# Output stores taken out of the last residual step of a fused encoder layer, and the last tile's moved to SyncE

## The edit

The store is no longer part of `DX`. A new item `SY` carries it, which the list places after the next `DX` or the next `U`, whichever comes first, so that GpSimd takes the next row block's power before it waits for the sums of this one. The stores of the last tile are issued by SyncE, each as two halves of 512 columns with a semaphore for each half; the last `SY` comes behind `HO`, the store of `nh_p`, in the list, and the one before it ahead of `HO`. Beside that some semaphores are merged.

```diff
+def place_stores(items, NT):
+    out, due = [], []
+    for it in items:
+        out.append(it)
+        if it[0] == "DX":
+            due.append(("SY",) + it[1:])
+        if due and (it[0] == "DX" and len(due) > 1 or it[0] in ("U", "H")):
+            out.append(due.pop(0))
+    return out + due
...
     out.append(("HO",))
-    return out
+    return place_stores(out, NT)
...
-    nk_dma = [sem(f"nk_dma{h}") for h in range(4)]
+    nk_dma = sem("nk_dma")
...
-                h.scalar_tensor_tensor(x0, src, stat_of(t)[0:P, 60 + j:61 + j], x0, ALU.mult, ALU.add)
+                h.scalar_tensor_tensor(x0, src, stat_of(t)[0:P, 60 + j:61 + j], x0, ALU.mult, ALU.add).then_inc(
+                    S["d_x0"], 1)
...
-                q.wait_ge(S["d_x"], no(*it))
+            elif k == "SY" and it[1] < NT:
+                t, j = it[1], it[2]
+                q.wait_ge(S["d_x"], no("DX", t, j))
                 if t == 0:
                     h.dma_start(out=ys_d, in_=xs_sb[:, :]).then_inc(S["st_ys"], 16)
                 else:
...
+            elif k == "SY" and it[1] == NT:
+                t, j = it[1], it[2]
+                r0 = (t - 1) * TT + j * 128
+                for half, done in enumerate(("d_x0", "d_x")):
+                    cols = slice(512 * half, 512 * half + 512)
+                    q.wait_ge(S[done], no("DX", t, j))
+                    h.dma_start(out=y_d[r0:r0 + 128, cols], in_=x_of(t, j)[:, cols]).then_inc(S["st_last"], 16)
...
-        for t in range(max(NT - 2, 1), NT + 1):
+        for t in range(max(NT - 2, 1), NT):
             for j in range(4):
                 q.wait_ge(st_y[t % 3][j], 16 * x_turn(t))
+        q.wait_ge(S["st_last"], 128)
```

More of the change, by code:

```diff
@@ L642, in build_program @@
              "f_full", "f_sq", "f_evac", "f_e", "f_rstd", "f_x", "g_full", "g_evac", "u_full", "u_hm",
-             "d_full", "d_sq", "d_evac", "d_ss", "d_rstd", "d_x", "fold_full", "fold_evac", "ws", "ufp_done",
-             "hist_zero", "gain", "bcl", "ld_vec", "ld_id", "ld_wp", "ld_bs", "ld_gain", "ld_bc", "ld_xs", "ld_cpool",
-             "ld_sh", "wt_full", "wt_evac", "st_misc", "st_ys"]
+             "d_full", "d_sq", "d_evac", "d_ss", "d_rstd", "d_x", "d_x0", "fold_full", "fold_evac", "ws", "ufp_done",
+             "gain", "bcl", "ld_vec", "ld_id", "ld_wp", "ld_gain", "ld_bc", "ld_xs", "ld_hist",
+             "ld_sh", "wt_full", "wt_evac", "st_misc", "st_ys", "st_last"]
     S = {n: sem(n) for n in names}
@@ L895, in tensor_program @@
                 q.wait_ge(S["wu_evac"], no("W", 0, "u", 0))
-                q.wait_ge(S["ld_cpool"], 32)
-                q.wait_ge(S["ld_bs"], 16)
+                q.wait_ge(S["ld_hist"], 48)
                 take(it)
@@ L929, in tensor_program @@
                 if dma2(t):
-                    for hd in range(4):
-                        q.wait_ge(nk_dma[hd], 16 * (t - 2))
+                    q.wait_ge(nk_dma, 64 * (t - 2))
                 else:
@@ L1285, in vector_program @@
                 if dma2(t - 1):
-                    q.wait_ge(nk_dma[hd], 16 * (t - 3))
+                    q.wait_ge(nk_dma, 64 * (t - 3))
                 h.reciprocal(tE2[:, 0:T], tE1[:, 0:T]).then_inc(S["gb_rec"], 1)
@@ L1421, in gpsimd_program @@
         h.dma_start(out=ident[:, :], in_=cid_d).then_inc(S["ld_id"], 16)
-        h.memset(hist, 0.0).then_inc(S["hist_zero"], 1)
+        h.memset(hist, 0.0)
         h.memset(mhalf, -0.5)
@@ L1472, in gpsimd_program @@
                         load_cast(n)
-                    q.wait_ge(S["hist_zero"], 1)
                     for c in range(2):
-                        h.dma_start(out=hist[32 * c + 17:32 * c + 32, :], in_=cpool_d[c]).then_inc(S["ld_cpool"], 16)
-                    h.dma_start(out=late(8, 1)[0:64, :], in_=cbs_d).then_inc(S["ld_bs"], 16)
+                        h.dma_start(out=hist[32 * c + 17:32 * c + 32, :], in_=cpool_d[c]).then_inc(S["ld_hist"], 16)
+                    h.dma_start(out=late(8, 1)[0:64, :], in_=cbs_d).then_inc(S["ld_hist"], 16)
             elif k == "N2S":
@@ L1564, in sync_program @@
                 q.wait_ge(S["p_full"], no(*p_item(t - 1, 3, 3)))
-                h.dma_start_transpose(out=nk[:, :, hd * 128:(hd + 1) * 128], in_=nkT_p[:, hd, :]).then_inc(nk_dma[hd], 16)
+                h.dma_start_transpose(out=nk[:, :, hd * 128:(hd + 1) * 128], in_=nkT_p[:, hd, :]).then_inc(nk_dma, 16)
             elif k == "TL" and dma2(it[1]):
```

## The computation

```python
def layer(x, pool_hist, n_valid, S0, g_pre_mix, w_in, ..., g_post_ffn):
    h = rmsnorm(x, g_pre_mix)
    z = h @ w_in
    u, zq, zf, zi, zg = jnp.split(z, ...)
    y_pool = pool_mix(concat(pool_hist, u), ...)           # trailing means
    S1, o = hgrn_run(S0, ...)                              # gated recurrence, 4 heads
    y_mix = concat(y_pool, rmsnorm(o, g_hg_norm) * silu(zg)) @ w_out
    x = x + rmsnorm(y_mix, g_post_mix)
    h2 = rmsnorm(x, g_pre_ffn)
    f = (silu(h2 @ w_gate) * (h2 @ w_up)) @ w_down
    x = x + rmsnorm(f, g_post_ffn)                         # this is stored
    return x, new_pool, S1
```

## Where the time went without the edit

| | |
|---|---|
| time, median of 3 runs | 2831.36 us (2830.67 to 2834.04) |
| span of the profiled execution, slowest core | 2828.7 us (cores 2823.9 to 2828.7) |
| its TensorE busy | 2756.0 us, 97% |
| VectorE, ScalarE, GpSimd busy | 59%, 36%, 18% |
| `y` stores (64, 512 KB) from GpSimd, median issue to landing | 8.9 us |
| the last two `y` stores, median issue to landing | 3.0 us |
| the last `y` store's packets move | about 2821.0 to 2822.3 us |
| `nh_p` store (256 KB) from SyncE: start, time of the issue, issue to landing | 2791.7, 0.39, 6.2 us |
| SyncE's wait in the closing barrier | 5.7 us |

### Profiler output for the unedited kernel

The page is one execution under the profiler, slowest core; times in us unless marked ns, Lnnn a source line. Parts: engine busy times, 40 slices in busy tenths (PEclk is TensorE's granted clock), DMA queues, the critical chain, the costliest instruction groups (busy, mean ns, idle before and its releaser), DMA issues.

```text
span 2828.7 us, 46552 instructions; the slowest of 8 cores (2823.9 to 2828.7 us)
## 1 busy us (share of the span) xinstructions
PE 2756.0 (97%) x15388; PEld 1275.2 (45%) x15388; DVE 1659.8 (59%) x2261; ACT 1015.1 (36%) x2273; POOL 497.2 (18%) x855
## 2 busy tenths in 40 slices
PE   6988999999999999999999999999999999999998
PEld 3444444444444444444444444444444444444443
DVE  5665556565656656665665765566565565655422
ACT  4734333333432333333343433333343333333211
POOL 3511111111111211112111121211111111111100
PEclk9999999999999999999999999999999999999999
DMA  9398797665767567576656666566575656655553
GB/s 186 123 199 185 182 241 200 199 194 161 227 170 225 170 182 211 164 229 161 219 168 185 217 173 223 163 214 188 159 230 176 220 165 197 193 160 197 160 179 116
DMA packets 255716, 531.20 MB, mean 188 GB/s; under 512 B 183919, under 2 KB 186829, under 8 KB 208250
## 3 DMA queue, kind: packets, MB, share of 16 engines
q1 hardware_dynamic: 242010, 467.40, 55.5%
q0 software_dynamic: 13472, 60.82, 9.2%
HBM read 452.83 MB, written 59.34 MB: 181 GB/s over the span
## 4 chain that ended last, share of the span: by engine, by line
PE 91%; DMA 3%; DVE 2%; issue 2%; ACT 1%; POOL 1%; DVEq 0%; SPq 0%; ACTq 0%; POOLq 0%
PE psum L1010 41%; PE psum L1024 21%; PE psum L878 11%; PE psum L995 8%; PE psum L884 7%; DMA xb<-x 1%; PE psum L941 1%; PE psum L966 1%; DMA wgu_s<-ring 1%; DMA ring<-w_in 1%; DMA ring<-w_down 1%; PE psum L924 1%; DVE fb L1287 0%; PE psum L952 0%; DMA early<-xs 0%
## 5 line engine op out<-in xcount | busy, mean ns | idle before, releaser
L1010 PE MATMUL psum<-actF,ring 128*128 128x512 bf16 x5568 | 1238.0, 380 | 10.9 <-DVE hT L1368 6.8
L1010 PEld LDWEIGHTS psum<-actF,ring 128*128 128x128 bf16 x5568 | 534.3, 98 | 638.3 <-issue 18.1
L1024 PE MATMUL psum<-ring,hT 128*128 128x512 bf16 x2816 | 635.6, 379 | 1.8 <-DVE fb L1384 1.8
L1368 DVE TENSOR_TENSOR hT<-sgate,psum 128x512 bf16<-128x512 bf16 x352 | 241.0, 685 | 412.8 <-PE psum L1010 404.2
L1024 PEld LDWEIGHTS psum<-ring,hT 128*128 128x128 bf16 x2816 | 274.7, 98 | 334.6 <-issue 5.4
L1175 ACT ACTIVATE sgate<-psum 128x512 bf16<-128x512 f32 (+1 forms) x374 | 213.1, 570 | 482.3 <-PE psum L1010 477.4
L878 PE MATMUL psum<-actT,ring 128*128 128x512 bf16 x1536 | 356.2, 381 | 3.3 <-DMA ring<-w_in 1.8
L1126 ACT ACTIVATE Sbf<-S 128x512 bf16<-128x512 f32 x256 | 161.0, 629 | 366.1 <-DVE S L1314 239.3
L1417 POOL TENSOR_SCALAR stat<-stat 128x1 f32<-128x1 f32 (+1 forms) x260 | 66.1, 254 | 1231.1 <-ACT junk L1134 684.0
L878 PEld LDWEIGHTS psum<-actT,ring 128*128 128x128 bf16 x1536 | 150.2, 98 | 185.2 <-issue 7.8
L884 PE MATMUL psum<-ring,actT 128*128 128x512 bf16 x960 | 220.6, 379 | 2.0 <-DMA ring<-w_in 2.0
(11 more groups left out here) (177 smaller groups left out, 2012.2 us busy)
## 6 DMA issues: line engine op xcount, KB each, us to landing
ring<-wgu_s SPq DMA_DIRECT2D x163, 1024.0 KB, 7.6
ring<-win_s SPq DMA_DIRECT2D x70, 1024.0 KB, 6.5
ring<-wdn_s SPq DMA_DIRECT2D x60, 1024.0 KB, 6.9
xb<-x SPq DMA_DIRECT2D x64, 512.0 KB, 10.9
y<-xb POOLq DMA_DIRECT2D x64, 512.0 KB, 8.9
ring<-wout_s SPq DMA_DIRECT2D x30, 1024.0 KB, 6.8
ring<-wdn_s SPq DMA_DIRECT2D x30, 768.0 KB, 5.9
ring<-w_gu POOLq DMA_DIRECT2D x11, 1024.0 KB, 16.6
```

Source lines behind the costliest of these rows:

```text
L1010: ins = h.matmul(bank(it)[:, 0:T], sv[:, 0 if k == "G" else 1, kc, lo:lo + 128], actF_of(t)[:, kc, 0:T], start=(kc == 0), stop=(kc == 7))
L1024: ins = h.matmul(bank(key)[0:P, :], hT_of(t)[:, fc, j * 128:j * 128 + P], sv[:, f, :], start=(fc == 0), stop=(fc == NFC - 1))
L1368: h.tensor_tensor(hT_of(t)[:, fc, 0:T], sgate[g % 2][:, 0:T], bank(it)[:, 0:T], ALU.mult).then_inc(S["u_hm"], 1)
```

## On the chip

New time over old: 0.9972, so close to no change.

The changed kernel takes 0.9972 of the time of the kernel before, with a 95% interval of 0.9964 to 0.998. Both were run 18 times, and the ratio is taken from the fast runs alone, 13 of the changed kernel's, as in the others the cores of a die ran at a lower granted clock. On 2831.36 us the ratio means 7.9 us less (5.7 to 10.2), or 2823.4 us. The medians over all 18 runs are 2825.65 and 2833.68 us. The forecast was 1.2 us less, 2830.2 us, so the measured time lies under the forecast range.

A forecast was written before the change was run, and what follows sets the result against it. The prediction took TensorE to bound the kernel, busy 2196.54 of 2200 us between 400 and 2600 us. With no change in the middle and 1.2 us less at the end, 2831.36 us became about 2830.2 us, range 2827.8 to 2832.8 us.

The forecast's parts named there:

- It lands [...] at 2823.0, and the closing barrier follows: At the end: GpSimd's last store lands at 2823.0, then the barrier; from SyncE about 2821.8, 1.2 us sooner.
- reckoned with 6.2 us to its landing: Near the end: the `nh_p` store leaves at about 2815, lands at 2821.2, no later than the last half.
- The power that it takes sooner feeds VectorE, and VectorE has room: Between 400 and 2600 us: GpSimd no longer waiting for the sums gives back at most 3.5 us, likely nothing.
- the sum: Whole kernel: 2831.36 us minus 1.2 us at the end, no change in the middle, about 2830.2 us.
- The way to slower: Over the kernel: later stores double SyncE's waits, 45 us more; a fifth reaching TensorE through weight loads gives about 2840 us.
- the slack that the forecast assumed: In the middle: SyncE waits 45.1 us for stores, yet TensorE hardly stands still, so its loads have slack; no change.

The follow-up runs named there:

- run 18: Not a label of one run: the changed kernel and the kernel before were each run 18 times; the changed kernel takes 0.9972 of the time before.

## Afterwards

### Why the prediction was wrong

The kernel became 0.28% faster (7.9 us, interval 5.7 to 10.2), where 1.2 us had been forecast. The main cause is that GpSimd was taken off two paths: 3.1 us at the end, where the kernel ends some 7.6 to 7.9 us after GpSimd's last instruction, and 3.1 us in the median at the hand-over, the start of the last cycle, where VectorE had waited 1.1 us a row block for GpSimd (2.7 us by that wait alone, 4.8 us on two cores where the granted clock had fallen behind it).

- **"It lands [...] at 2823.0, and the closing barrier follows": this step failed.** It put the last store's landing on the path and behind it a closing barrier of unchanged length, 5.7 us before. The trace of before has the DRAIN that closes GpSimd's queue from 2820.0 to 2828.5, and the span ends 0.2 us behind it, with SyncE through at 2823.0. The landing did come 1.4 us sooner behind the last matmul's start (7.4 to 6.0 us), close to the 1.2 us forecast, but that is not what was gained. The 256 KB store of `nh_p` from SyncE, reckoned with 6.2 us to its landing, took 2.6 to 2.7 us and landed at 2.2 us, far ahead of the last half. What was gained is that GpSimd's last instruction ahead of the DRAIN is now its last power, which ends 2.22 us behind the last matmul's start in place of 4.97: 2.75 us, and its closing takes 7.60 us from there in place of 7.91, another 0.31. The sum is the 3.06 us measured. With only the last tile's stores given back to GpSimd the end went from 10.06 to 13.07 us; with only a wait for the sums added to GpSimd, and no transfer, it went to 11.70 us; with whole stores from SyncE, which land 0.6 us later, it stayed at 10.06 us. The Trainium skill, page "VectorE: DVE Perf Modes", section "The DRAIN you can't avoid", says that the DRAINs of the runtime's preamble and postamble are a constant of about 12 ns on all five engines. The DRAIN here is another: by its line in the profile it belongs to the kernel's own closing block. SyncE's took 7 ns, and GpSimd's 7574 to 8502 ns in the profiled runs, so it cannot be priced as the runtime's.
- **"The power that it takes sooner feeds VectorE, and VectorE has room", so likely nothing is gained: this step failed too.** It was drawn from the mean of 400 to 2600 us, where it holds: TensorE's matmuls from 518 to 2661 us took 0.1 us less. It fails at the start of the last cycle, which lies outside that stretch. There is no projection of a next tile between the down products there, so the four row blocks follow each other as fast as VectorE and GpSimd can work them, and VectorE's next work is what TensorE waits for. The store's 0.6 us of issue and the wait for the sums stood ahead of the next power, so a block took 3.3 us in place of 2.4, 2.7 us over three blocks. TensorE's waits for VectorE there fell from 3.2 us in two to 0.6 us in one. With only the placing undone, each store directly behind its sums again, they were 3.2 us again.
- **The clock adds to it on some cores.** In the profiled run of before, TensorE's granted clock was at the half level of 1.2 GHz for 3.4 us on four of the eight cores (2 to 5). It fell there at 2702 to 2707 us, between 0.1 us ahead of and 0.7 us behind the end of the wait at the hand-over in which TensorE had stood still for 2.8 us. It fell on six of eight cores with the placing alone undone, and on none of the 32 cores of the four kernels with the new placing. On core 5 the granted clock's mean over 2706 to 2710 us was 0.61 before and 1.00 changed, and cores 3 and 5, where it fell, gained 4.8 us at the hand-over where cores 0, 1 and 6 gained 2.7.
- **The start was not in the sum.** At 380 to 388 us, between the first two tiles, the placing took away TensorE's waits for VectorE by the same mechanism: two, of 0.6 and 0.5 us, on core 0 before, none changed, and 1.0 and 0.5 us with only the placing undone. The matmuls' lead grew by 1.8 us there on each of the six cores. At about 421 us part of it was given back on some cores: ScalarE waits there for an `x` load to land, TensorE for ScalarE (2.2 us on core 0 of the changed kernel, nothing on core 0 before; but 2.3 and 2.7 us on core 7), and arriving sooner can mean only waiting longer. Net it is 0.7 us by the table, and 2.2 us with the first 518 us taken as one stretch (median 504.3 us before, 502.1 changed). That stretch has medians of 500.4 to 501.2 us in three more kernels with the new placing and 505.6 us with the placing undone, but the cores of one kernel lie 5 to 17 us apart in it. So a gain of a few us is likely the placing's, and its size is not shown.
- **The way to slower: its first half came, its second did not.** The stores that leave a row block later were to double SyncE's waits for them, and late weight loads were to hold back TensorE. The waits did nearly double: 20.3 us a core as the mean of the eight before, 38.8 us changed, 16.9 us with only the placing undone. The 45.1 us that the forecast read was core 7, which had the most. But TensorE's stretch of 518 to 2661 us took 2143.05 us, 2143.11 before, so none of it reached TensorE: there the slack that the forecast assumed was real.

The named shares add to 2.6 - 1.9 + 0.1 + 3.1 + 3.1 = 7.0 us by the table, or to 2.2 + 0.1 + 3.1 + 3.1 = 8.5 us with the start as one stretch. Both lie inside the interval of the measured 5.7 to 10.2 us.

### What to carry to other kernels

Before pricing the end of a kernel, see which engine's queue ends last, its closing DRAIN included: here a wait that kept GpSimd 1.67 us longer cost 1.64 us, while landings had 3 to 5.5 us to spare. An engine that waits for a result only to issue its store should take the next block's work first. And look for hand-overs, the first and the last cycle above all, where the filler work between the blocks is missing: 3 us lay there beside 2140 us in which the same order cost nothing.

### What the runs showed of the hardware

- GpSimd's closing DRAIN ended 7.60 us after its last instruction where that was arithmetic, 7.57 us after a bare wait, and 7.91 us after a store's issue, the same to 0.01 us on eight cores of each kernel. No run here shows what fills this time. It was 7.6 us although GpSimd's last transfer had been issued some 110 us earlier. SyncE's took 7 ns. The waits view puts the others' wait for it down to TensorE's queue ("PEq"), which had long been done.
- From the end of VectorE's last sum to the landing of the last store: 3.6 us for 512 KB issued by GpSimd, 2.8 us for 512 KB from SyncE, 2.2 us for the second of two halves from SyncE (SyncE's release, less 3.8 us for the end of the sum behind the last matmul).
